# Query and key projections with rotary pairs in separate accumulators, and query groups interleaved with conv gate groups

**Profiler page.** One profiled execution on the slowest core, in us unless ns is written; L12 is line 12 of the kernel. 1 busy time (PEld: TensorE's weight loads), 2 busy tenths in 40 slices (PEclk: granted clock), 3 DMA queues, 4 the chain that ended last, 5 costly groups with the idle time before them and its releaser, 6 DMA issues.

```text
span 599.0 us, 13395 instructions; the slowest of 8 cores (594.2 to 599.0 us)
## 1 busy us (share of the span) xinstructions
PE 562.8 (94%) x4880; PEld 307.1 (51%) x4880; DVE 241.6 (40%) x411; ACT 374.2 (62%) x501; POOL 167.1 (28%) x180
## 2 busy tenths in 40 slices
PE   1799999999999899999799999999999999999995
PEld 1354444444434344445456666666666666655442
DVE  1476121402657687495312222222222222235675
ACT  2564111233323222693579999999999999966544
POOL 2232000003998775100002223333333333230000
PEclk9999999999999999999979999999999999999999
DMA  8967945324000090004792000000000000032334
GB/s 163 289 219 129 225 68 107 58 48 71 1 1 1 1 139 3 1 1 115 214 210 98 2 3 2 3 1 2 3 1 2 3 2 2 2 106 106 141 142 176
DMA packets 14815, 42.86 MB, mean 72 GB/s; under 512 B 2848, under 2 KB 6944, under 8 KB 13472
## 3 DMA queue, kind: packets, MB, share of 16 engines
q1 hardware_dynamic: 11200, 30.40, 16.0%
q0 software_dynamic: 3264, 11.54, 12.1%
q10 hardware_dynamic: 288, 0.07, 0.1%
HBM read 43.04 MB, written 8.39 MB: 86 GB/s over the span
## 4 chain that ended last, share of the span: by engine, by line
PE 55%; ACT 34%; issue 6%; DMA 3%; ACTq 1%; DVE 1%; POOL 0%; DVEq 0%; POOLq 0%
ACT Eb L424 33%; PE PA L191 23%; PE PA L198 10%; PE PA L349 6%; PE PB L244 5%; PE PB L349 3%; DMA wsl<-w_in 3%; PE PB L310 1%; PE PB L207 1%; PE PB L279 1%; PE PA L279 1%; PE PB L168 1%; PE PA L292 1%; ACTq L423 1%; PE PB L250 1%
## 5 line engine op out<-in xcount | busy, mean ns | idle before, releaser
L424 ACT ACTIVATE Eb<-PA 128x1024 bf16<-128x1024 f32 x256 | 235.8, 1115 | 19.2 <-PE PA L292 18.9
L310 PE MATMUL PB<-Vg,Eb 128*128 128x129 bf16 x2048 | 162.4, 223 | 3.1 <-issue 2.8
L310 PEld LDWEIGHTS PB<-Vg,Eb 128*128 128x128 bf16 x2048 | 117.7, 98 | 57.9 <-issue 57.8
L191 PE MATMUL PA<-hT,wsl 128*128 128x512 bf16 x640 | 143.2, 379 | 0.0
L292 PE MATMUL PA<-QT,KT 64*128 64x256 bf16 x1024 | 101.7, 273 | 1.7 <-ACT Eb L424 1.1
L191 PEld LDWEIGHTS PA<-hT,wsl 128*128 128x128 bf16 x640 | 62.2, 98 | 75.0 <-issue 0.5
L587 DVE RECIPROCAL small<-PB 128x4 f32<-128x4 f32 x32 | 5.8, 183 | 161.1 <-PE PB L310 153.0
L198 PE MATMUL PA<-wsl,hT 128*128 128x512 bf16 x256 | 59.6, 387 | 4.9 <-DMA wsl<-w_in 3.5
L713 POOL TENSOR_TENSOR at_t<-at_o 128x512 f32<-128x512 f32 x16 | 16.6, 1038 | 155.4 <-DVE at_o L595 155.4
L292 PEld LDWEIGHTS PA<-QT,KT 64*128 64x128 bf16 x1024 | 36.3, 93 | 30.4 <-issue 3.6
L399 ACT ACTIVATE qbb<-PA 128x512 bf16<-128x512 f32 x32 | 19.1, 597 | 44.2 <-PE PA L191 44.2
(11 more groups left out here) (91 smaller groups left out, 539.5 us busy)
## 6 DMA issues: line engine op xcount, KB each, us to landing
xf<-x SPq DMA_DIRECT2D x16, 512.0 KB, 20.1
xr<-x SPq DMA_DIRECT2D x16, 512.0 KB, 9.5
out<-xr SPq DMA_DIRECT2D x15, 512.0 KB, 2.6
wsl<-w_in POOLq DMA_DIRECT2D x7, 1024.0 KB, 10.2
u<-uT SPq DMA_DIRECT2D x32, 64.0 KB, 4.2
wpw<-w_pw POOLq DMA_DIRECT2D x4, 512.0 KB, 13.0
wout<-w_out POOLq DMA_DIRECT2D x1, 2048.0 KB, 23.0
cosT<-c_cos SPq DMA_DIRECT2D x1, 1024.0 KB, 15.5
```

The costliest lines, as they stand in the source:

```text
L191: ins = pe.matmul(PA[:, g % 4, :], lhsT=wsl[:, slot, dt, col * 128:(col + 1) * 128], rhs=hT[:, dt, tc * 512:(tc + 1) * 512], start=(dt == ...
L310: ins = pe.matmul(PB[:, 2 * st + q2, j * 256:j * 256 + 129], lhsT=Eb[:, g % 3, j, kp * 256 + q2 * 128:kp * 256 + (q2 + 1) * 128], rhs=Vg[: ...
L424: act.activation(out=Eb[:, g % 3, :, :], in_=PA[:, 2 * (g % 2):2 * (g % 2) + 2, :], func=AF.Exp, scale=0.125).then_inc(s_e, 1)
```

**Starting point.**

| what | value |
|---|---|
| time, median of 3 runs | 599.79 us (595.77 to 601.4) |
| the profiled execution, its own time | 600.0 us |
| its span on the slowest core | 599.0 us (cores 594.2 to 599.0) |
| TensorE matmul busy | 562.8 us, 94% |
| ScalarE, VectorE, GpSimd busy | 374.2, 241.6, 167.1 us |
| chain that ended last, by engine | TensorE 55%, ScalarE 34%, issue 6%, DMA 3% |
| TensorE's granted clock, mean over the span, by core | 0.991 to 0.995 of full speed |
| GpSimd's additions into KT | 1273 ns each, 16 of them |
| ScalarE's copies to bf16 for the rotation | 597 ns each, 32 of them |

**Computes.**

```python
h = rmsnorm(x, norm_g[l])
p = jnp.einsum("bsd,de->bse", h, w_in[l])
a_gate = p[..., 2 * C:3 * C]
q = p[..., o:o + A]
k = p[..., o + A:o + 2 * A]
...
def rope(t, seq_len):            # on q and on k, head dim 64
    t1, t2 = t[..., :half], t[..., half:]
    rot = jnp.concatenate([-t2, t1], axis=-1)
    return t * cos + rot * sin
...
y_a = conformer_conv_branch(a_val, a_glu, ...) * jax.nn.silu(a_gate)
y_b = diff_attention_branch(q, k, v, ...) * jax.nn.silu(b_gate)
x = x + jnp.einsum("bse,ed->bsd", jnp.concatenate([y_a, y_b], axis=-1), w_out[l])
```

**Change tried.** The columns of the query and key weights are reordered on the host so that the first halves of four half-heads make one group and the second halves of the same four the next group: the two members of a rotary pair stand on one partition, in two accumulators. VectorE multiplies each accumulator by cosines and by sines (the rA and rB tiles, two pairs of groups deep), and GpSimd subtracts and adds into a bf16 tile (yt) in the new partition order. Thirty-two transfers of 128 KB put its rows in QT and KT at the partitions where scores expect them. Rotation products, ScalarE's copies and the rotation matrix are gone. Two query groups now follow each two conv gate groups; the key groups follow as eight pairs.

```diff
...
-    qbb, _ = sb("qbb", [128, 2, 512], BF16)
-    rt1, _ = sb("rt1", [128, 2, 512], F32)
-    rt2, _ = sb("rt2", [128, 2, 512], F32)
+    sb("rope", [128, 5120], BF16)
...
+    rA, _ = sb("rA", [128, 2, 2, 512], F32, at=Z_at + 16384)
+    rB, _ = sb("rB", [128, 2, 2, 512], F32, at=Z_at + 24576)
+    yt, _ = sb("yt", [128, 2, 2, S], BF16, at=G_at)
...
-            elif g < 64:
-                pe.wait_ge(s_sga, g - 47)
+            elif g < 80 and g % 4 < 2:
+                pe.wait_ge(s_sga, (g - 48) // 4 * 2 + g % 4 + 1)
             elif g < 96:
-                pe.wait_ge(s_qb, g - 63)
-                pe.wait_ge(s_t1, g - 63)
+                m = (g - 48) // 4 if g < 80 else (g - 64) // 2
+                pe.wait_ge(s_t2 if g % 2 else s_t1, m + 1)
...
-        def rot(n):
-            b = n % 2
-            pe.wait_ge(s_qb, n + 1)
-            if n >= 2:
-                pe.wait_ge(s_t2, n - 1)
-            pe.matmul(PB[:, b, :], lhsT=rotm[:], rhs=qbb[:, b, :], start=True, stop=True).then_inc(s_rot, 1)
...
-        for i in range(16):
-            fm_group(48 + i, 0, i % 4, i // 4)
-        pe.wait_ge(d_const, 16 * 8)
-        for n in range(32):
-            slot = 1 + n // 16
-            if n % 16 == 0:
-                pe.wait_ge(d_w[slot], SLAB_VALUE[4 + n // 16])
-            fm_group(64 + n, slot, n % 4, n % 16 // 4)
-            if n > 0:
-                rot(n - 1)
-        rot(31)
+        for i in range(8):
+            for e in range(2):
+                fm_group(48 + 4 * i + e, 0, (2 * i + e) % 4, (2 * i + e) // 4)
+            if i == 0:
+                pe.wait_ge(d_w[1], SLAB_VALUE[4])
+            for e in range(2):
+                fm_group(50 + 4 * i + e, 1, i // 4 * 2 + e, i % 4)
+        pe.wait_ge(d_w[2], SLAB_VALUE[5])
+        for m in range(8):
+            for e in range(2):
+                fm_group(80 + 2 * m + e, 2, m // 4 * 2 + e, m % 4)
+        pe.wait_ge(d_const, 16 * 7)
 
         def conv(g):
-            if g < 2:
-                pe.wait_ge(s_t2, 32)
-            else:
+            if g >= 2:
                 pe.wait_ge(s_cv, g - 1)
...
-        pe.wait_ge(s_add, 32)
+        pe.wait_ge(d_y[0], 256)
+        pe.wait_ge(d_y[1], 256)
         pe.wait_ge(s_ya, 12)
...
         for i in range(16):
-            act.wait_ge(s_pj, 49 + i)
-            act.activation(out=sga[:, i % 4, i // 4 * 512:(i // 4 + 1) * 512], in_=PA[:, i % 4, :],
+            g = 48 + i // 2 * 4 + i % 2
+            act.wait_ge(s_pj, g + 1)
+            act.activation(out=sga[:, i % 4, i // 4 * 512:(i // 4 + 1) * 512], in_=PA[:, g % 4, :],
                            func=AF.Silu).then_inc(s_sga, 1)
-        for n in range(32):
-            act.wait_ge(s_pj, 65 + n)
-            if n >= 2:
-                act.wait_ge(s_rot, n - 1)
-            act.activation(out=qbb[:, n % 2, :], in_=PA[:, n % 4, :], func=AF.Copy).then_inc(s_qb, 1)
...
+        act.wait_ge(d_y[0], 256)
+        act.wait_ge(d_y[1], 256)
         for i in range(NT):
             act.wait_ge(s_pj, 97 + i)
...
-        def rope_sin(n):
-            dve.wait_ge(s_rot, n + 1)
-            dve.tensor_tensor(out=rt2[:, n % 2, :], in0=PB[:, n % 2, :],
-                              in1=sinT[:, n % 16 // 4 * 512:(n % 16 // 4 + 1) * 512], op=ALU.mult).then_inc(s_t2, 1)
-
         dve.wait_ge(d_cs, 32)
-        for n in range(32):
-            tc = n % 16 // 4
-            if n > 0:
-                rope_sin(n - 1)
-            dve.wait_ge(s_pj, 65 + n)
-            dve.wait_ge(s_qb, n + 1)
-            if n >= 2:
-                dve.wait_ge(s_add, n - 1)
-            dve.tensor_tensor(out=rt1[:, n % 2, :], in0=PA[:, n % 4, :], in1=cosT[:, tc * 512:(tc + 1) * 512],
+        dve.wait_ge(s_u, 16)
+        for m in range(16):
+            ga = 50 + 4 * m if m < 8 else 64 + 2 * m
+            cs = slice(m % 4 * 512, (m % 4 + 1) * 512)
+            dve.wait_ge(s_pj, ga + 1)
+            if m >= 2:
+                dve.wait_ge(s_add, 2 * m - 2)
+            dve.tensor_tensor(out=rA[:, m % 2, 0, :], in0=PA[:, ga % 4, :], in1=cosT[:, cs], op=ALU.mult)
+            dve.tensor_tensor(out=rB[:, m % 2, 1, :], in0=PA[:, ga % 4, :], in1=sinT[:, cs],
                               op=ALU.mult).then_inc(s_t1, 1)
-        rope_sin(31)
+            dve.wait_ge(s_pj, ga + 2)
+            dve.tensor_tensor(out=rA[:, m % 2, 1, :], in0=PA[:, (ga + 1) % 4, :], in1=sinT[:, cs], op=ALU.mult)
+            dve.tensor_tensor(out=rB[:, m % 2, 0, :], in0=PA[:, (ga + 1) % 4, :], in1=cosT[:, cs],
+                              op=ALU.mult).then_inc(s_t2, 1)
 
         for g in range(NGR):
             dve.wait_ge(s_cm, g + 1)
-            if g == 13:
+            if g == 0:
+                dve.wait_ge(s_t2, 16)
+            if g == 8:
                 dve.wait_ge(s_add, 32)
             dve.tensor_scalar(out=cT[:, g, :], in0=PB[:, g % 2, :], scalar1=colv[:, CB + g:CB + g + 1], scalar2=None,
...
         load_slab(5)
-        for n in range(32):
-            if n == 0:
-                pool.wait_ge(s_pj, 64)
+        for m in range(16):
+            if m == 8:
+                pool.wait_ge(s_pj, 78)
                 load_slab(6)
-            if n == 16:
-                pool.wait_ge(d_u, 16 * 32)
-            ct, tc = n % 4, n % 16 // 4
-            pool.wait_ge(s_t2, n + 1)
-            pool.wait_ge(s_t1, n + 1)
-            if n < 16:
-                pool.tensor_tensor(
-                    out=QT[:, ct, :].rearrange("p (a i r) -> p r a i", a=4, r=16)[:, 4 * tc:4 * tc + 4, :, :],
-                    in0=rt1[:, n % 2, :].rearrange("p (r a i) -> p r a i", r=4, a=4),
-                    in1=rt2[:, n % 2, :].rearrange("p (r a i) -> p r a i", r=4, a=4),
-                    op=ALU.add).then_inc(s_add, 1)
-            else:
-                pool.tensor_tensor(out=KT[:, ct, tc * 512:(tc + 1) * 512], in0=rt1[:, n % 2, :],
-                                   in1=rt2[:, n % 2, :], op=ALU.add).then_inc(s_add, 1)
+            pb, tc = m // 4 % 2, m % 4
+            if m in (8, 12):
+                pool.wait_ge(d_y[pb], 128)
+            pool.wait_ge(s_t2, m + 1)
+            for e, r, op in ((0, rA, ALU.subtract), (1, rB, ALU.add)):
+                if m < 8:
+                    o = yt[:, pb, e, :].rearrange("p (a i r) -> p r a i", a=4, r=16)[:, 4 * tc:4 * tc + 4, :, :]
+                    i0, i1 = [r[:, m % 2, z, :].rearrange("p (r a i) -> p r a i", r=4, a=4) for z in range(2)]
+                else:
+                    o = yt[:, pb, e, tc * 512:(tc + 1) * 512]
+                    i0, i1 = r[:, m % 2, 0, :], r[:, m % 2, 1, :]
+                pool.tensor_tensor(out=o, in0=i0, in1=i1, op=op).then_inc(s_add, 1)
...
+        for pp in range(4):
+            sp.wait_ge(s_add, 8 * pp + 8)
+            if pp == 2:
+                sp.wait_ge(d_u, 16 * 32)
+            dst = KT if pp >= 2 else QT
+            for e in range(2):
+                for unit in range(4):
+                    sp.dma_start(out=dst[64 * (unit % 2) + 32 * e:64 * (unit % 2) + 32 * e + 32, pp % 2 * 2 + unit // 2, :],
+                                 in_=yt[32 * unit:32 * unit + 32, pp % 2, e, :]).then_inc(d_y[pp % 2], 16)
...
+    def split(o):
+        return [o + 128 * (2 * p + u // 2) + 64 * (u % 2) + 32 * e + d for p in range(2) for e in range(2)
+                for u in range(4) for d in range(32)]
     cols = [range(2560, 3072), list(range(512, 768)) + list(range(0, 256)),
-            list(range(768, 1024)) + list(range(256, 512)), range(1024, 1536), range(1536, 2048), range(2048, 2560),
+            list(range(768, 1024)) + list(range(256, 512)), range(1024, 1536), split(1536), split(2048),
             range(3072, 3584)]
...
```

More of the change, by code:

```diff
@@ L49, in build @@
     c_identb = din("c_identb", [128, 128], BF16)
-    c_rot = din("c_rot", [128, 128], BF16)
     c_phase = din("c_phase", [128, 128], BF16)
@@ L66, in build @@
     identb, _ = sb("identb", [128, 128], BF16)
-    rotm, _ = sb("rotm", [128, 128], BF16)
     phm, _ = sb("phm", [128, 128], BF16)
@@ L125, in build @@
     d_x = [sem("d_x%d" % i) for i in range(NT)]
+    d_y = [sem("d_y%d" % i) for i in range(2)]
     d_w = [sem("d_w%d" % i) for i in range(3)]
@@ L128, in build @@
     d_xq = [sem("d_xq%d" % i) for i in range(3)]
[L129 to L132, removed]
+    s_xtp, s_pj, s_cm, s_sm, s_pw, s_sc, s_pv, s_ybt, s_po = [
+        sem("pe_" + n) for n in ("xtp", "proj", "conv", "stat", "pw", "score", "pv", "ybt", "po")]
+    s_rms, s_lam, s_th, s_sga, s_v, s_csq, s_g, s_la, s_sil, s_e, s_ybe, s_f = [
+        sem("act_" + n) for n in ("rms", "lam", "tanh", "sga", "v", "csq", "gate", "lnstat", "silu", "exp",
                                   "ybe", "fin")]
@@ L498, in prog_dve @@
                           op0=ALU.mult).then_inc(s_cst, 1)
-        dve.wait_ge(d_const, 16 * 8)
+        dve.wait_ge(d_const, 16 * 7)
         dve.tensor_tensor(out=lam4[:, 0, :], in0=lam4[:, 0, :], in1=lam4[:, 1, :], op=ALU.mult)
@@ L744, in prog_sp @@
             load_x(t)
```

(4 more changed lines are left out.)

**After the run.** Faster: a run takes 1.3% less time than it did.

The changed kernel took 590.91 us (median) against 598.92 us for the kernel before on the same chip. The ratio is 0.987, with a 95% interval of 0.982 to 0.992: 8.0 us by the medians, or 1.3% by the ratio, faster. One of the four executions of the changed kernel took 619.2 us, with a granted clock of 0.934 and 0.939 on two cores of one die; such slow executions occur with most kernels here, the one before too; they stand in the medians and are left out of the ratios and the profiles, and in the first experiment two of four times remain without them. The profiled execution took 590.65 us, its span on the slowest core is 589.6 us (583.0 to 589.6).

A forecast was written before the change was run, and what follows sets the result against it. TensorE was taken to bound the kernel where the change acts; 7.9 us with products and holds gone plus a 2.4 us stop made 10.3 us, so 599.8 - 10.3 = 589.5 us, range 585 to 595.

The forecast's parts named there:

- 10.3 us had been forecast: Query and key stretch up to the convolution: 7.9 us with products and short holds gone, plus 2.4 us, sum 10.3 us.
- 0.9 us in the forecast: Query and key stretch: short holds of TensorE by GpSimd, 0.9 us of the 7.9 us forecast to go.
- the 2.4 us stop ahead of the convolution: TensorE's stop from 203.87 to 206.32 us, claimed to go because the convolution's banks are now free; 2.4 us.
- moved convolution, statistics and attention forward whole: After the query and key stretch: these stages should all start earlier by the full gain, 10.3 us.
- VectorE and GpSimd would fit: Query and key groups: VectorE 2.8 us against TensorE's 3.5 us per pair; GpSimd 2 x 2.2 us, interleaved query pairs 6.9 us.
- The strongest way to the other side: Key pairs: second query copy takes 34 us beside the weight slab, TensorE held 12 us, about 607 us; slower by over 1% 0.05.

The follow-up runs named there:

- the first experiment: The changed kernel with GpSimd's four pointwise-weight transfers issued one by one behind casts 3 to 6 of the convolution; 588.87 and 590.1 us.

**Why the prediction was right in its range, and which term failed.**

The main cause of the measured 8.0 us: TensorE was the limit of the query and key stretch, and the change took 32 rotation products of 0.22 us and the stops around them out of it. From ScalarE's first silu of a conv gate group to the first convolution group the stretch fell from 90.2 to 79.6 us on every core, 10.6 us, where 10.3 us had been forecast. With 32 such products put back on TensorE, waited for by nothing, the stretch grew by 6.9 us and the kernel took 597.3 us, 0.35% under the kernel before (0.994 to 0.999). The other 3.7 us of the 10.6 us are, by an estimate from the trace before, some 2.2 us of TensorE's stop ahead of the convolution (2.4 us in the forecast; the last product ran inside it) and some 1.5 us of holds by GpSimd (0.9 us in the forecast): a group and its product came every 1.94 us, but six times in a row on core 5, from 169.2 to 182.3 us, about every 2.2 us, which is GpSimd's time for an addition into QT.

The forecast of 589.5 us was 1.4 us from the measured 590.9 us. Its gain was too large by a good 2 us, and the step that failed is the one that let the 2.4 us stop ahead of the convolution go for good and moved convolution, statistics and attention forward whole. The convolution did start at once, but three groups later TensorE stopped again, for 1.95 us on core 0 and 3.49 us on core 5. The first statistics product needs a cast by GpSimd, and GpSimd first had to finish the last rotary additions and then issue the four transfers of the pointwise weights, 2.6 us on its queue. In the kernel before, that issue stood in the same place and hid behind the late convolution: on core 5 the first cast ended 1.1 us before TensorE asked for it. With only the issue moved behind the casts, the convolution's stretch fell from 41.55 us (six cores) and 44.4 us (two) to 39.3 or 39.4 us on all eight. With GpSimd's wait for the second query copy (the transfers that empty the buffer its key pairs use next) taken away as well, the kernel took 588.2 us, 1.8% under the kernel before (0.977 to 0.987), about the whole of the 10.6 us. VectorE, which evicts the first convolution group only after its last rotary multiplications, was in the same order in these runs, so it is not the cause.

Part of the nearness to the forecast is luck. In the profiled executions the convolution's stretch, which the forecast held unchanged, grew by 1.9 us on average over the cores, and the stretch from the first score to the last exponential, held unchanged too, shrank by 2.1 us. And the kernel before took 598.9 us beside the changed one, where the forecast had started from 599.8 us.

The Trainium skill, in "DMA: Bandwidth & Descriptors", section "SWDGE vs HWDGE vs iDMA", states that a transfer that converts types has to be issued by GpSimd, where descriptors are computed in software. The trace agrees in that the issue occupies GpSimd, 2.61 us for four float32 transfers into a bfloat16 tile; that no other queue could have issued them was not tried.

That VectorE and GpSimd would fit was right, but only by the interleaving, which the prediction passed over in half a sentence. GpSimd takes 4.4 us for a query pair. Interleaved pairs come every 6.9 us; with the query groups put behind the gate groups they come every 3.46 us, TensorE is held, and the kernel took 598.0 us (ratio 0.998, 0.996 to 1.001). In this kernel, with the pointwise weights issued ahead of the first cast, the gain on the slowest core needs both the removal of the products and the spreading of the query pairs.

The strongest way to the other side, a second query copy that lands late beside the weight slab, exists but is small. On core 5 the copy had landed 15.3 us after its first transfer was issued, where that way had counted 34 us for its eight transfers; GpSimd waited 3.68 us for it, on four of eight cores between 3.0 and 3.7 us, where a hold of 12 us on TensorE had been priced. The buffers, two pairs deep, kept the wait from TensorE until the convolution. On the two cores that waited 3.0 and 3.2 us TensorE's stop there was the same 1.95 us as without a wait; on cores 1 and 5, which waited 3.7 us, it was 3.49 us, for the most part because the last rotary addition then met VectorE's building of a weight tile and took 2.46 or 2.48 us instead of 1.27. On these two cores TensorE also lost its full clock for a while (0.50 after the stop), and they had the two longest spans of the profiled execution.

What stays open: from the first score to the last exponential the cores took 237.3 us on average after and 239.4 us before. From 300 to 310 us the granted clock was under 0.97 of full speed on four cores before and on none after; why was not tried. In the run with the products put back, six of eight cores show a lowered clock between 300 and 320 us again, so a part of what that run lost may be of this kind; but two of eight cores fell to 0.83 from 300 to 310 us in the run of 588.2 us as well, so the products are not needed for it.

**What to carry to other kernels.**

When a change removes a stop of the limiting engine, list what the other engines did during that stop; work that hid in it, such as a transfer's issue ahead of a cast, becomes the next stop. A helper engine that is slower than the limiting one in a stage needs its work spread among groups that do not use it, and the test is its time for one unit against the interval at which units arrive. Issue transfers on a computing engine's queue behind the work that others wait for.

**What the runs showed of the hardware.**

A stop of TensorE can cost more than its length. On core 0 of the kernel before, the 2.4 us stop ahead of the convolution was followed by a granted clock of 0.72 and 0.50 of full speed (0.50 is the lower of the two levels, 1.2 of 2.4 GHz), and the first three convolution groups took 7.68 us, as on five of the eight cores; on core 5, after the same stop, the clock held and they took 6.00 us. Windows of core 0 before:

```profile
core 0: us, PE busy (x) PEld busy (x) DVE busy (x) ACT busy (x) POOL busy (x), PEclk, DMA share, GB/s
206.00:208.00 2.00, 1.94 (x7) 0.86 (x8) 0.00 (x0) 0.00 (x0) 2.00 (x4) 0.72 0.00 0
208.00:210.00 2.00, 2.00 (x6) 0.67 (x5) 0.61 (x1) 0.00 (x0) 1.86 (x3) 0.50 0.18 9
```

After the change, the 3.49 us stop on core 5 was followed by 0.50 and 0.62, the 1.95 us stop on core 0 by no loss. In the run with the weights issued later no such stop is left, and the convolution's stretch is the same on all cores within 0.07 us.

VectorE's building of a convolution weight tile from two SBUF operands takes 1.35 us alone and took 2.46 us when it started 0.03 us after a rotary addition of GpSimd (core 0 after, 197.00 us); the rotary multiplications, with one operand in PSUM, stayed at 0.69 us beside the same additions. On core 5 after, where the tile began 0.01 us ahead of the addition, the tile took 1.35 us and the addition 2.46 us. The Trainium skill, in "SBUF — State Buffer", section "Who interferes with whom", states that a VectorE instruction with two SBUF inputs contends with a GpSimd instruction that reads SBUF, and that contention for the ports they share is an exclusive lock. The trace agrees: 2.46 us is near 1.27 us and 1.35 us in a row, in either order.
